# Attention masks as 64-row products in the scores' array tiling

**Trace summary.** How to read it: one execution, slowest core, us unless ns; L and a number is a source line. 1 busy time by engine, 2 the same in 40 slices (tenths; PEclk the granted TensorE clock), 3 DMA queues, 4 the chain that set the end, 5 groups by cost and what they waited for, 6 DMA issues and landing times.

```text
span 1195.5 us, 22349 instructions; the slowest of 8 cores (1188.1 to 1195.5 us)
## 1 busy us (share of the span) xinstructions
PE 1090.2 (91%) x6351; PEld 551.1 (46%) x6476; DVE 685.3 (57%) x1335; ACT 563.3 (47%) x1311; POOL 141.0 (12%) x179
## 2 busy tenths in 40 slices
PE   3676989889769999999999999989999999999997
PEld 1332444444435666655554454434444444444443
DVE  5887247666855666665656667624433333347765
ACT  3765447656534655656666555534321111124322
POOL 1000005434510000000000000120003111000011
PEclk9888999999989999999999999999999999999999
DMA  9676538711047322245524796692217855019633
GB/s 209 161 143 115 116 61 140 139 49 43 27 71 107 58 50 55 50 81 87 84 54 81 120 134 125 110 152 41 36 71 77 98 73 66 2 33 226 148 123 124
DMA packets 202935, 111.81 MB, mean 94 GB/s; under 512 B 165696, under 2 KB 190528, under 8 KB 202816
## 3 DMA queue, kind: packets, MB, share of 16 engines
q1 hardware_dynamic: 148352, 67.87, 26.9%
q0 software_dynamic: 54464, 42.51, 23.7%
HBM read 91.30 MB, written 16.84 MB: 90 GB/s over the span
## 4 chain that ended last, share of the span: by engine, by line
PE 66%; DVE 11%; ACT 7%; DMA 7%; issue 7%; DVEq 1%; ACTq 0%; SPq 0%; POOL 0%; POOLq 0%
PE bank L545 17%; PE bank L921 9%; PE bank L881 6%; DMA kqT<-kqn 6%; PE bank L916 5%; PE bank L938 5%; PE bank L957 5%; PE bank L755 3%; PE bank L732 2%; PE bank L914 2%; PE bank L696 2%; PE bank L569 2%; PE bank L563 1%; PE bank L947 1%; ACT PT L1046 1%
## 5 line engine op out<-in xcount | busy, mean ns | idle before, releaser
L545 PE MATMUL bank<-wbuf,hTo 128*128 128x512 bf16 x1119 | 261.3, 380 | 3.3 <-DVE kqn L1317 0.8
L545 PEld LDWEIGHTS bank<-wbuf,hTo 128*128 128x128 bf16 x1152 | 128.8, 119 | 98.9 <-issue 1.2
L1046 ACT ACTIVATE PT<-bank 128x512 bf16<-128x512 f32 x192 | 104.3, 597 | 35.6 <-PE bank L571 35.4
L921 PE MATMUL bank<-hTo,wfc 128*128 128x512 bf16 x496 | 117.5, 379 | 0.8
L1202 ACT ACTIVATE sg<-bank 128x512 f32<-128x512 f32 x64 | 38.2, 597 | 152.0 <-PE bank L921 152.0
L1303 DVE TENSOR_REDUCE ssq<-sqs 128x8 f32<-128x512 f32 x117 | 79.7, 681 | 26.7 <-ACT sqs L1035 24.7
L545 PE MATMUL bank<-wbuf,hTh 128*128 128x512 bf16 x331 | 81.6, 389 | 2.4 <-DVE kqn L1317 1.7
L881 PE MATMUL bank<-hTo,wbuf 128*128 128x512 bf16 x374 | 82.5, 379 | 0.9 <-issue 0.4
L1316 DVE TENSOR_TENSOR tr<-bank,rs 128x128 f32<-128x128 f32 x117 | 34.1, 292 | 80.2 <-ACT rs L995 79.8
L993 ACT ACTIVATE rs<-ssq 128x8 f32<-128x8 f32 x117 | 24.5, 209 | 117.6 <-DVE ssq L1303 117.2
L921 PEld LDWEIGHTS bank<-hTo,wfc 128*128 128x128 bf16 x512 | 50.1, 98 | 60.4
(11 more groups left out here) (211 smaller groups left out, 1953.8 us busy)
## 6 DMA issues: line engine op xcount, KB each, us to landing
wbuf<-w_in POOLq DMA_DIRECT2D x26, 512.0 KB, 6.9
xt<-xs SPq DMA_DIRECT2D x18, 512.0 KB, 5.2
xr<-xs SPq DMA_DIRECT2D x16, 512.0 KB, 4.2
out<-of POOLq DMA_DIRECT2D x16, 512.0 KB, 2.9
scr<-ost SPq DMA_DIRECT2D x32, 130.0 KB, 2.1
nat<-scr SPq DMA_DIRECT2D x32, 130.0 KB, 3.5
ubst<-xs SPq DMA_DIRECT2D x8, 512.0 KB, 4.9
scru<-ubb POOLq DMA_DIRECT2D x16, 256.0 KB, 2.4
```

What stands on the lines that cost most here:

```text
L545: mm = pe.matmul(m.banks[tile % 4], lhsT=m.hsrc(b.L0, 128, b.d, c), rhs=W[:, c, :], start=(c == 0), stop=(c == 7))
L921: mm = pe.matmul(B[2 * p + 1], lhsT=wt[:, goff + c, :], rhs=m.hTo[:, c, tok], start=(c == 0), stop=(c == 7))
L1046: act.activation(out=m.PT[e % 4], in_=m.banks[4 + which], func=AF.Exp, scale=0.125).then_inc(s["ex"], 1)
```

**Starting point.**

- median of 3 runs: 1198.57 us (1197.71 to 1206.12)
- span of the profiled execution, slowest core: 1195.5 us (cores 1188.1 to 1195.5)
- TensorE matmul busy: 1090.2 us, 91%, 6351 instructions
- TensorE weight load busy: 551.1 us, 46%
- VectorE busy: 685.3 us, 57%
- ScalarE busy: 563.3 us, 47%
- share of TensorE in the chain that ended last: 66%
- mask products (lines 562 and 563): first at 352.0 us, last at 791.8 us

**Task.**

```python
def _strided_window_attention(q, k, v, n_steps):
    ...
    s = jnp.einsum('nbqhd,nbkhd->nbhqk', qb, k2) * (hd ** -0.5)
    a = jnp.arange(blk)[:, None]
    c = jnp.arange(2 * blk)[None, :]
    dist = blk + a - c
    in_band = (dist >= 0) & (dist <= n_steps)
    exists = (jnp.arange(nb)[:, None, None] > 0) | (c >= blk)[None]
    mask = in_band[None] & exists
    s = jnp.where(mask[None, :, None], s, -jnp.inf)
    m = jnp.max(s, axis=-1)
    pr = jnp.exp(s - m[..., None])
    l = jnp.sum(pr, axis=-1)
    o = jnp.einsum('nbhqk,nbkhd->nbqhd', pr, v2) / jnp.swapaxes(l, 2, 3)[..., None]
```

**Change tried.** Each of the two mask products of a call, with 128 rows and 512 columns, becomes four of 64 rows and 128 columns. A product handles one block of keys (previous or current) and one half of the 128 queries: the weights are 64 rows, one for each query of the half, that hold that query's mask over 128 keys, and the moving operand is a 64 by 64 identity, read twice for the two heads. Rows 0 to 63 of the array write one bank, rows 64 to 127 the other. The constant tile shrinks from 13 to 7 blocks of 128 columns.

```diff
-        self.cbf = self.alloc("cbf", [128, 13 * 128], BF16)
+        self.cbf = self.alloc("cbf", [128, 7 * 128], BF16)
         self.ident = self.cbf[:, 0:128]
-        self.tri = self.cbf[:, 4 * 128:5 * 128]
-        self.mask4 = self.cbf[:, 5 * 128:9 * 128]
-        self.mask4h = self.cbf[:, 9 * 128:13 * 128]
+        self.cur_mask = [self.cbf[:, k * 128:(k + 1) * 128] for k in (1, 2)]
+        self.prev_mask = [self.cbf[:, k * 128:(k + 1) * 128] for k in (3, 4)]
+        self.halo_mask = [self.cbf[:, k * 128:(k + 1) * 128] for k in (5, 6)]
...
 def pe_attention(nc, m, s):
     pe = nc.tensor
+
+    def band(xb, yb, prev):
+
+
+        for n, (kk, half) in enumerate(((0, 0), (0, 1), (1, 0), (1, 1))):
+            keys = (prev, m.cur_mask)[kk][half]
+            for bank, rows in ((xb, slice(0, 64)), (yb, slice(64, 128))):
+                out = bank.rearrange("p (i k n q) -> p i k n q", k=2, n=2, q=64)[:, :, kk, half, :]
+                units = m.ident[rows, rows].unsqueeze(1).to_broadcast([64, 2, 64])
+                pe.matmul(out, lhsT=keys[rows, :], rhs=units, start=(n == 0), stop=False, skip_group_check=True)
+
     def scores(b, st):
         call = 2 * b.m + st
-        msk = m.mask4h if b.prev_halo else m.mask4
...
-        pe.matmul(xb, lhsT=m.ident, rhs=msk, start=True, stop=False, skip_group_check=True)
-        pe.matmul(yb, lhsT=m.ident, rhs=msk, start=True, stop=False, skip_group_check=True)
+        band(xb, yb, m.halo_mask if b.prev_halo else m.prev_mask)
...
+    query, key = kp % 64, qp
+    m_cur = [np.where(key > query + half, NEG, 0.0) for half in (0, 64)]
+    m_prev = [np.where(key < query + half, NEG, 0.0) for half in (0, 64)]
+    m_halo = m_prev if hf == 1 else [np.full((128, 128), NEG)] * 2
+    cbf = np.concatenate([ident, *m_cur, *m_prev, *m_halo], axis=1).astype(NPBF)
```

More of the change, by code:

```diff
@@ L139, in dram @@
         self.pT_d = din("pT", [256, T], F32)
-        self.cbf_d = din("cbf", [128, 13 * 128], BF16)
+        self.cbf_d = din("cbf", [128, 7 * 128], BF16)
         self.trif_d = din("trif", [128, 128], F32)
@@ L428, in sp_gla @@
                 sp.dma_start(out=dst, in_=src).then_inc(s["const_b"], 16)
-            sp.dma_start(out=m.cbf[:, 128:13 * 128], in_=m.cbf_d[:, 128:13 * 128]).then_inc(s["mask_in"], 16)
+            sp.dma_start(out=m.cbf[:, 128:7 * 128], in_=m.cbf_d[:, 128:7 * 128]).then_inc(s["mask_in"], 16)
         if u >= 16:
@@ L1801, in _host_consts @@
     ident = np.eye(128, dtype=np.float32)
-    m_prev = np.where(kp >= qp, 0.0, NEG).astype(np.float32)
-    m_cur = np.where(kp <= qp, 0.0, NEG).astype(np.float32)
-    m_halo = m_prev if hf == 1 else np.full((128, 128), NEG, np.float32)
     tri = (kp <= qp).astype(np.float32)
-    cbf = np.concatenate([ident, m_prev, m_cur, m_halo, tri, m_prev, m_cur, m_prev, m_cur,
-                          m_halo, m_cur, m_halo, m_cur], axis=1).astype(NPBF)
+    query, key = kp % 64, qp
[3 more added lines that the diff above has]
+    cbf = np.concatenate([ident, *m_cur, *m_prev, *m_halo], axis=1).astype(NPBF)
     return cbf, tri
```

**Estimate beforehand.** TensorE, busy 48.8 to 49.5 of every 50 us in the attention stage, was taken as the limit. 1198.6 us less about 16.5 (18 over 96 calls, 1 to 2 given back) gave 1182 us, range 1177 to 1191.

**Outcome.** The edit saved 0.62% of the run time.

The change takes 1193.4 us (median of 13 runs) where the kernel before takes 1199.6 us (13 runs): a ratio of 0.9938, 95% interval 0.9923 to 0.9954. By the ratio that is 7.4 us, where 16.5 us were forecast. Runs in which the clock of a die was disturbed count in these two medians, but in no ratio and in no time given further down.

A forecast was written before the change was run, and what follows sets the result against it.

The forecast's parts named there:

- The cost of a call: Attention stage, last PV or first mask product to first score: falls from 0.52 to 0.33 us, by 0.19 per call.
- the 18 forecast: Attention stage on TensorE: 0.19 us saved per call, over 96 calls 18 us.
- a run of short instructions is fed too slowly: Eight masks between PV and scores at 0.06 us each: call 0.58 us, time near 1204 us; no separate chance given.
- What is taken off TensorE here comes off the time almost whole: Attention stage, 352 to 792 us: TensorE is the limit, so about 16.5 of 18 us saved reach the total.
- 1 to 2 us given back: Attention stage: a faster TensorE sooner meets waits for PT and kqT, costing 1 to 2 us.
- the little waiting in 400 to 780 us: Attention stage: TensorE's recorded waits on other engines are 3.5 us, for PT, in all of that stretch.
- a busy TensorE: Attention stage, stretches shown: TensorE busy 48.8 to 49.5 of every 50 us, DVE and ACT near 30.

**Why the prediction was wrong.**

The forecast was 1182 us (1177 to 1191); the kernel takes 1193.4.

- **The cost of a call: right.** The forecast was that the masks and the change of the array's tiling fall from 0.52 to 0.33 us per call. In the trace the way from the last product with V to the first score falls from 0.55 to 0.36 us, and the step from one call to the next by 0.208 us in the median: over 96 calls 20 us, a little more than the 18 forecast.
- **That a run of short instructions is fed too slowly, so that the kernel gets slower (the rival named): not in the masks.** The eight mask products take 0.23 us, in pairs, as the scores do. A small delay is there behind the scores: in about 11 of 90 calls per core the first projection product starts 0.37 to 0.43 us after the last score instead of 0.15, against 2 of 90 before. That is 2.3 us per core, its cause is not shown, and the forecast had no term for it.
- **"What is taken off TensorE here comes off the time almost whole", and 1 to 2 us given back: wrong.** This is the step that failed. The forecast rested on TensorE being busy almost all the time and waiting little for others. Of the 20 us taken off TensorE, 8.5 arrive at the end of the attention stage on the mean core, and 7.4 in the measured time (ratio 0.9938). More than half is given back, about 11 us.

**The main cause** is that TensorE, once faster, meets a ring that goes through the other engines at nearly the same pace: the DMA transpose of kqT (keys and queries), VectorE, which waits for it near the head of an iteration, VectorE's sums of squares behind that, ScalarE, which waits for the sums and has the exponential behind them, its output PT, and the product with V. TensorE's recorded wait for PT in the attention stage rose from 6.9 to 11.3 us (mean of the cores), that for kqT from 6.4 to 7.3; by the starts, the steps that end at a product with V or at a mask took 8.1 us more beyond their usual length than before. Shown by moving one wait alone: with the scaling of kqT moved behind VectorE's sums, the changed kernel took 1186.0 us, 5.5 us less by the ratios (0.9892 against 0.9938), while the same edit in the kernel before gained nothing (1201.3 us, two runs, beside 1199.9); with that order the masks are worth 15.3 us.

**The second part** is that the transposes are slower where weight loads run beside them: 4.5 us in the median against 3.1. With those loads cut in the later groups, the changed kernel took 0.9896 of the time before and the old masks 1.0003, so the masks are worth 12.8 us. With both edits they are worth 17.3 us (0.9865 against 1.0009): nearly the whole 18 that the forecast worked out for TensorE, and the steps to the products with V and to the masks are then only 0.5 us above those of the kernel before with the same edits. Stretches at a granted clock of 0.50 cost about 2 us per core more than before; they don't explain the rest, as the changed kernel with the later scaling of kqT loses as much to them and is faster.

**What misled.** The forecast took the little waiting in 400 to 780 us (3.5 us for PT) and a busy TensorE as proof that the others have room. These rows say how long TensorE waited, not by how little the others were in time, and a wait that is over before the modelled end of the last product isn't in them at all (by the starts, the steps to the products with V held 11.3 us beyond their usual length, where 6.9 us of waits were recorded). The same trace held the warning: ScalarE idle 109.5 us for VectorE's sums and VectorE 32.7 us for the transposes, in 352 to 785 us, and in the chain of work that ended last the transposes held 13.5% of that stretch. These waits alone prove nothing, as moving the scaling in the kernel before cut ScalarE's to 66.2 us and brought no time; they were the sign to ask how much slack was left. VectorE and ScalarE were busy only about 60% of the time, but they were idle in order, each waiting for the next member of the ring. The Trainium skill (TensorEngine Tiling (Array Packing), PSUM Bottleneck) says that "Tiling speeds up TensorE but not PSUM evacuation"; the waits for PT, which rose by 4.4 us, agree in kind, though ScalarE here was late and not full.

**Still open:** why the first eight calls bring 0.7 us even with both edits, and the last group 0.8 (weight loads still run uncut beside the first, which may or may not be why); what delays the first projection product behind the scores; and how much the spread of the cores costs, as the slowest core sets the time. The profiled spans range over 7.4 us before, 16.6 after and 11.5 with both edits, but the kernel before has medians of 10.3 and 12.7 over its other runs, and the change 14.8.

**What to carry to other kernels.**

Before forecasting that time taken off a busy engine comes off the total, look at the waits of the engines that feed it: an engine that is idle about 40% of the time can still be just in time, and in a program that runs in order one wait for a DMA at the head of an iteration delays everything behind it. To test for it, move the suspected wait in the kernel before and in the kernel after: where it costs or does nothing in the one and pays in the other, the slack was what the change used up. Put the wait for a transfer as late in the program as its consumer allows; too late shows as well (TensorE's wait for kqT itself went from 7.3 to 14.7 us here). Keeping such transfers apart from bulk loads should help too; that was shown by cutting the loads, and no run moved them.

**What was not expected of the hardware.**

- A DMA transpose of kqT took 3.1 us in the median with no weight load under way and 4.5 us beside one of 512 KB, up to 9.9 (8.5 of 38.5 per core over 5 us between 500 and 770 us in the change, 6.5 before it, 1.2 with the loads cut).
- The change of the array's tiling cost about 0.10 us wherever it was put: behind the masks before, ahead of them after.
- A gap of 1.72 us on TensorE was followed by 3.4 us at a granted clock of 0.50, and a gap of 2.15 us on another core by none. Such stretches cost 0.4 us per core in the attention stage before the change (the fall at its start left out) and 2.6 after it.
- Behind a run of 64-row products, about 11 of 90 calls per core had the next 128-row product 0.37 to 0.43 us after the last score instead of 0.15, in the change and in all its edited forms; before, 2 of 90.
